# Constant products in an unused PSUM bank at six places of a two-block transformer kernel

## The edit

A helper `keep_busy(bank, n)` issues n products of the identity (128x128, float32) with 512 columns of constants into one PSUM bank that nothing reads. It is called at six places in PE's stream, for 37 products in all: ahead of the transposes of `win` (5), between the first attention's last product and its wait for `o_ready` (6), ahead of `f1` (5) and `in2` (5), ahead of `norm("out_ssd")` (8), and in `f2` behind the last turn (8), where a wait for `u_ready` stands ahead of it.

```diff
+            def keep_busy(bank, n):
+
+                for _ in range(n):
+                    pe.matmul(ps[:, bank, :], ident, cst[:, C_BAND:C_BAND + 512], start=True, stop=True)
...
                 turn(f, conv, 0, NCH - 1)
+                if conv:
+
+                    pe.wait_ge(u_ready, 2 * NCH)
+                    keep_busy(0, 8)
                 down(u + 3 * NCH - 1, 0, f * NCH + NCH, False, True)
...
             feed_forward(0, False)
 
 
+            keep_busy(3, 5)
             norm("win")
...
             attention(0, 2)
+            keep_busy(0, 6)
             pe.wait_ge(o_ready, 2)
             norm("wout")
             to_1024("wout")
+            keep_busy(3, 5)
             feed_forward(1, False)
 
 
+            keep_busy(3, 5)
             norm("in2")
...
             pe.wait_ge(kv_act, 3)
             pe.wait_ge(kv_dve, 3)
+            keep_busy(2, 8)
             norm("out_ssd")
```

## The program it belongs to

```
h = swiglu(rms_norm(x, ffn1_pre), ffn1_w_gu, ffn1_w_down)      # f0
x = x + 0.5 * rms_norm(h, ffn1_post)
h = token_mixer(rms_norm(x, mix_pre), ..., w_in, ..., w_out)   # win, attention 0-1, wout
x = x + rms_norm(h, mix_post)
h = swiglu(rms_norm(x, ffn2_pre), ffn2_w_gu, ffn2_w_down)      # f1
x = x + 0.5 * rms_norm(h, ffn2_post)

u = rmsnorm(x, norm_mix_w) @ w_in                              # in2
y_ssd = ssd_mixer(u_ssd, ...)
y_mla = mla_mixer(u_mla, ...)      # mla, qup, kvup, attention 2-5; out_ssd beside it
x = x + concat(y_ssd, y_mla) @ w_out                           # out_ssd, out_mla
x = x + memory_attention(rmsnorm(x), rmsnorm(mem), wq, wk, wv, wo)   # mk, mv, mq, mo
x = x + conv_ffn(rmsnorm(x), w_ffn_up, conv_w, conv_b, w_ffn_down)   # f2
out = rmsnorm(x, norm_final_w)
```

## Where the time went without the edit

| | us |
|---|---|
| time before, median of 3 (1118.61 to 1119.6) | 1119.45 |
| span of the profiled execution | 1118.5 |
| PE busy | 1007.2 (90%) |
| DVE busy | 620.0 (55%) |
| ACT busy | 504.0 (45%) |
| share of the chain that ended last: PE, DVE, ACT | 82%, 10%, 6% |

### Profiler output for the unedited kernel

How to read it: one execution, slowest core, us unless ns; L and a number is a source line. 1 busy time by engine, 2 the same in 40 slices (tenths; PEclk the granted TensorE clock), 3 DMA queues, 4 the chain that set the end, 5 groups by cost and what they waited for, 6 DMA issues and landing times.

```text
span 1118.5 us, 13216 instructions
## 1 busy us (share of the span) xinstructions
PE 1007.2 (90%) x5007; PEld 849.3 (76%) x5007; DVE 620.0 (55%) x700; ACT 504.0 (45%) x672; POOL 67.5 (6%) x96
## 2 busy tenths in 40 slices
PE   5999999797779999997999886999998889999993
PEld 4788888586668888885887575987987768888882
DVE  4545445553455545545687387456553456666663
ACT  5444444432454444444545363524443256456551
POOL 5000000000000000000004331000000000000000
PEclk8999999997789999998998898999999999999997
DMA  9755555340245555653453133124453243654620
GB/s 291 243 185 188 188 186 192 115 168 1 76 140 180 188 188 188 188 188 132 131 189 112 57 113 115 38 76 169 173 186 112 76 150 126 213 172 165 224 76 38
DMA packets 106776, 166.00 MB, mean 148 GB/s; under 512 B 5676, under 2 KB 79692, under 8 KB 106604
## 3 DMA queue, kind: packets, MB, share of 16 engines
q1 hardware_dynamic: 104640, 160.39, 43.1%
q0 software_dynamic: 1936, 5.00, 1.5%
q10 hardware_dynamic: 160, 0.07, 0.0%
HBM read 164.38 MB, written 1.05 MB: 148 GB/s over the span
## 4 chain that ended last, share of the span: by engine, by line
PE 82%; DVE 10%; ACT 6%; issue 1%; DMA 0%; POOL 0%; DVEq 0%; POOLq 0%; SPq 0%; ACTq 0%
PE ps L1390 24%; PE ps L1392 23%; PE ps L1391 23%; PE ps L1607 2%; DVE w_lo L947 2%; ACT xs L518 2%; DVE arena L1285 2%; PE ps L1573 1%; ACT w_hi L498 1%; PE ps L1413 1%; DVE xs L961 1%; PE ps L1516 1%; PE ps L1509 1%; PE ps L1577 1%; PE ps L1588 1%
## 5 line engine op out<-in xcount | busy, mean ns | idle before, releaser
L947 DVE TENSOR_TENSOR w_lo<-raw,w_hi 128x2048 fp32r<-128x2048 f32 (+1 forms) x152 | 347.8, 2297 | 208.3 <-ACT w_hi L498 208.2
L1390 PE MATMUL ps<-w_hi,xT_hi 128*128 128x512 f32 (+2 forms) x930 | 361.1, 388 | 18.8 <-DVE xT_lo L976 8.1
L1391 PE MATMUL ps<-w_lo,xT_hi 128*128 128x512 f32 (+2 forms) x930 | 355.0, 382 | 0.0
L1392 PE MATMUL ps<-w_hi,xT_lo 128*128 128x512 f32 (+2 forms) x930 | 354.6, 381 | 0.0
L498 ACT ACTIVATE w_hi<-raw 128x2048 fp32r<-128x2048 f32 (+1 forms) x152 | 287.5, 1901 | 135.5 <-PE ps L1392 132.3
L1390 PEld LDWEIGHTS ps<-w_hi,xT_hi 128*128 128x128 f32 x930 | 177.3, 191 | 53.2 <-issue 11.1
L1392 PEld LDWEIGHTS ps<-w_hi,xT_lo 128*128 128x128 f32 x930 | 177.2, 191 | 33.9
L1391 PEld LDWEIGHTS ps<-w_lo,xT_hi 128*128 128x128 f32 x930 | 177.6, 191 | 31.7
L1390 PE MATMUL ps<-w_hi,hT_hi 128*128 128x512 f32 x264 | 104.5, 396 | 10.1 <-DVE hT_lo L1033 7.3
L1392 PE MATMUL ps<-w_hi,hT_lo 128*128 128x512 f32 x264 | 103.4, 392 | 0.0
L1391 PE MATMUL ps<-w_lo,hT_hi 128*128 128x512 f32 x264 | 103.4, 392 | 0.0
(11 more groups left out here) (231 smaller groups left out, 917.9 us busy)
## 6 DMA issues: line engine op xcount, KB each, us to landing
raw<-in_ffn_w_gu SPq DMA_DIRECT2D x88, 512.0 KB, 4.7
raw<-in_ffn_w_down SPq DMA_DIRECT2D x44, 512.0 KB, 4.0
raw<-in_w_ffn_up SPq DMA_DIRECT2D x44, 512.0 KB, 5.1
raw<-in_w_in SPq DMA_DIRECT2D x38, 512.0 KB, 4.4
raw<-in_w_out SPq DMA_DIRECT2D x24, 512.0 KB, 4.1
raw<-in_w_ffn_down SPq DMA_DIRECT2D x22, 512.0 KB, 4.2
raw<-in_w_mem_k SPq DMA_DIRECT2D x8, 512.0 KB, 4.0
raw<-in_w_mem_v SPq DMA_DIRECT2D x8, 512.0 KB, 4.5
```

Source lines behind the costliest of these rows:

```text
L947: TTn(w_lo[k % RING][:, 0:n], raw[k % RING][:, 0:n], w_hi[k % RING][:, 0:n].bitcast(F32), ALU.subtract).then_inc(resid, 1)
L1390: pe.matmul(out_, lh, rh, start=first, stop=False, **kw)
L1391: pe.matmul(out_, lh, rl, start=False, stop=False, **kw)
L1392: return pe.matmul(out_, ll, rh, start=False, stop=last, **kw)
```

## A guess before measuring

PE was taken to bound the kernel nearly everywhere. The terms 8.5 - 1.7 - 1.6 - 1.2 - 0.2 gave +3.8 us, so 1123.3 us, range 1120.3 to 1127.5, with a chance of 0.72 for slower.

## On the chip

The kernel now needs 0.68% more time.

The changed kernel takes 1127.93 us (median of 6 runs, 1123.39 to 1131.11); the kernel before, timed beside it, 1119.53 us (6 runs). The ratio is 1.0068 with a 95% interval from 1.0048 to 1.0088: slower by 5.4 to 9.9 us. The profiled execution is itself the slowest of the six, with a span of 1129.3 us.

The account below looks back on a forecast made before the run.

Parts of the forecast that it names:

- main term: Ahead of the `out_ssd` transposes: eight added products run after the wait, adding 9.8 us; faster transposes return 1.2: +8.5 us.
- The price of one product: At all six places: one added product takes 0.86 us at full clock and 1.81 us at half clock.
- f2: Wait of 7.2 us filled by eight products; half of 3.7 us at half clock behind it comes back: -1.7 us.
- in2: Wait ahead of `in2`: low clock lasted until 523.9 us, 3.2 us after the first product; filling it gives -1.6 us.
- win and f1: Ahead of `win` and `f1`: sums of squares on ACT set the end, not the transposes; -0.2 us together.
- wout: Ahead of `wout`: -1.2 us if the clock returns after the first or second added product; otherwise six end 3.8 us late.
- saving terms: At the five places with room: -1.7 us at f2, -1.6 at in2, -1.2 at wout, -0.2 at win and f1.

## Afterwards

### Why the prediction was right in direction and main term, and short in size

The change puts products of constants, which nothing reads, at six places of TensorE's stream to keep its granted clock up. The forecast was 1123.3 us, in a range from 1120.3 to 1127.5, slower. The median was 1127.93 us, 0.4 us above that range; by the ratio of 1.0068 to the runs beside it, 1127.1 us on the scale of the first timing. So the direction is right and the rise about half of what came: 3.8 us forecast, 7.6 by the ratio.

**The main cause** of the slowdown is the eight products in front of the transposes of `out_ssd`. They are issued behind the wait for `kv_dve` 3, which is the very wait they would have to fill. PE idles 8.0 us with its clock falling to 0.50 (1.2 GHz), and when DVE's copy lands it does 9.75 us of constants before the transposes that ACT and DVE need. The forecast said so, with 9.8 us of added work, 1.2 us given back by transposes at full clock and +8.5 in the sum; the stretch from DVE's `xs` to the first scores grew by 8.49 us, which leaves 1.3 us given back. With these eight products alone the kernel took 1128.65 us, 0.73% more than the kernel before beside it, and that stretch grew by 8.6 us. With the same eight issued one wait earlier, alone, it took 1116.39 us, 0.22% less than before, with an interval from -0.45% to +0.02%. With the other five places alone it took 1116.51 us, 0.30% less.

In the trace after, the first transpose stands at 694.63 us in the timeline, where the record of the eight products, from 685.05 us on, is about to end (694.80), though its input had been ready before they began; nothing passed them. The Trainium skill says the same in "PSUM — Partial Sum Buffer", section "Engine vs sequencer instructions": "MATMULs start and complete in program order".

**The price of one product.** Forecast at 0.86 us on the full clock and 1.81 on half. Eight took 7.03 us on the full clock, 0.88 each, and 9.75 and 9.85 us where they began on the half clock, against 9.8 in the forecast (three at 1.81 and five at 0.86 add up to 9.7, and its +8.5 goes by that). Right.

**f2.** Here eight products fill a wait of 7.3 us near the end. Forecast -1.7 us, as half of 3.7 us at half clock, which would be 1.85. Right: in all four traces with the wait filled, the last stretch (from the wait to the sum of X) took 11.03 to 11.04 us, in the four without 12.69 to 13.06, a gain of 1.7 to 2.0. Here the chain behind the wait goes straight into weight products, and nothing is idle in between.

**in2.** The step that failed: "-1.6" for filling the wait ahead of `in2`, read from one trace in which the products behind the wait ran at half clock until 523.9 us. That low clock was one draw. Of four executions without added products at this place only that one was slow (the stretch behind the wait took 36.06 us; in the others 34.56 to 34.60), and with added products it is 34.55 to 34.59. So the added products took away nothing that is there in most executions, and no gain of 1.6 us can be counted against the runs.

**win and f1.** The second step that failed: "-0.2 together", since squares on ACT set the end there. The reading of the chain was right: the first weight product of `win` starts 9.69 us behind DVE's first step (L994) with the wait filled and without. But it looked only at the transposes and left out that they now end sooner and leave PE idle for 2.46 us (1.07 to 1.43 without filling) ahead of the weight products. In the trace after, the clock fell in or behind that idle time and the stretches from these waits through the weight products took 2.9 and 1.6 us more. This is no steady cost: with these two places alone the kernel took 1119.46 us, 0.07% more than before with an interval from -0.12% to +0.26%, and a slow start of win was also seen in a kernel without added products there (42.32 us, against 40.12 and 40.13 in two others). It explains part of what lifts this profiled execution to 1131 us; whether it lifts the median is not shown.

The Trainium skill, in "TensorE: Matmul & The Clock Gate", section "What's actually happening", calls the window over which activity is judged "free-running", so that the same kernel changes clock at different points in different runs. The traces agree as far as they go: with nothing added at `win`, its first weight products ran at 0.50 in one trace and at 1.00 in two.

**wout.** Six products ahead of the wait for `o_ready`. Forecast -1.2, on the condition that the clock returns after the first or second of them; otherwise they would end 3.8 us late (by its own rows 4.1: six at 1.81 us in a wait of 6.7). Neither came: in the trace after, the clock had been at 0.50 since 274 us and came back about 291, so the six took 7.80 us and ended about 1.2 us after the `xs` that the transposes wait for, the same in two other traces. From DVE's `xs` to L994 these three took 27.64 to 27.68 us, against 28.06 to 28.32 without added products: a gain of 0.4 to 0.7 us. Only in one kernel, where the clock came back earlier and the six took 6.5 us, was it 1.3 to 1.5. So this term was too large as well. The attention ahead of the wait varied by more than that, from 39.1 to 41.0 us, with nothing added in it. The forecast also had the low clock of the kernel before end at 291.6 us; the window from 291 us, with a clock of 0.61, puts it at 291.8, which changes little.

**The sum.** Of its saving terms only f2 came in at its size. An estimate from the stretches that are steady, 8.5 - 1.7 - 0.5 = 6.3 us, is nearer to the 7.6 than the forecast of 3.8: of what was missing, 1.6 us is the gain at in2 that was not there, 0.7 is the gain at wout that was too large, and 0.2 the gain at win and f1. The measured parts are +0.73% for the eight alone and -0.30% for the five others; their product, 1.0073 * 0.9970 = 1.0043, lies 0.0025 under the 1.0068 of all six, which their intervals allow. Where the rest comes from is not settled; several stretches of this kernel differ by 1 to 3 us between executions without any change in them.

### What to carry to other kernels

Filler work has to be issued ahead of the last semaphore of the wait that it is to fill, behind only those that make its own output bank free; one wait too late, as here, it neither fills the gap nor keeps the clock, and its length is added to the path, beginning at the low clock. Look in the waits for the filler's own line: if the idle time now stands in front of the filler, it is in the wrong place. Don't price a low clock from one trace: compare the stretch over several executions, and count a gain only where every one shows the low clock.

### What the runs showed of the hardware that was not expected

The granted clock behind a wait is not the same from one execution to the next. With nothing added at `in2`, the stretch took 36.06 us once and about 34.6 us three times; with nothing added at `win`, 42.32 us once and about 40.1 us twice. The kernel before and the two with only the eight products ahead of `out_ssd` issue the same work up to there, so the difference is not in the program. In `f2`, where PE idles 7.3 us, it was low every time.

The clock can also be low while PE works. In the trace after, in the last products of the first attention, it was 0.50 from 274 us and stayed there through an idle time of 1.85 us and through five us of the added products, though these ran without a gap. Three windows of 1 us of the kernel after (columns as in the windows above):

```profile
283.00:284.00 1.00, 1.00 (x6) 1.00 (x6) 0.00 (x0) 0.00 (x0) 0.00 (x0) 0.50 0.00 0
288.00:289.00 1.00, 1.00 (x2) 0.34 (x1) 0.00 (x0) 1.00 (x5) 0.00 (x0) 0.50 0.00 0
291.00:292.00 1.00, 1.00 (x4) 0.52 (x3) 1.00 (x3) 0.00 (x0) 0.00 (x0) 0.99 0.00 0
```

The first holds products of the attention, the other two the added ones. A busy PE is thus no sign of a full clock: the share of busy time in these windows is 1.00 at either level.
